# Experts of a hierarchical MoE: gate-up of the next pair ahead of down of this one, row gathers three pairs ahead, range clears, norm parameters and attention weights issued later

## The chip, the cores and the metric

The kernel runs on one core of a Trainium2 chip. The metric is the device time of one execution in microseconds (us), the median of repeated runs. Engines are named as the profile names them: PE is TensorE's matmul, PEld its weight load, DVE VectorE, ACT ScalarE, POOL GpSimd, SP SyncE, which only issues DMAs here.

## What is computed

One inference step of two layers over 320 tokens (256 of a prompt, 8 x 8 of samples), width 1024. Layer 0 mixes tokens with a Mamba-2 scan, layer 1 with latent attention. Behind each mixer come a LayerNorm, a mixture of 32 experts of which each token takes two, and a second LayerNorm. The part that matters here:

```python
def hier_moe(x, router, router_bias, w_gate, w_up, w_down):
    aff = sigmoid(x @ router)                       # (n, 32)
    grp  = best group of 8 experts by the sum of its two best scores
    eidx = the two best experts inside grp
    wts  = aff[eidx] / sum(aff[eidx])
    for every expert e:
        h    = silu(x @ w_gate[e]) * (x @ w_up[e])  # 1024 -> 256
        out += gate[:, e] * (h @ w_down[e])         # 256 -> 1024
```

All is in float32. The reference runs every expert over every token and weights by zero; the kernel runs every expert over the tokens that chose it.

## The kernel before, in words

`expert_layer` is called once per layer. A prologue normalises X, turns it, computes the router's logits and picks, and makes one list of row numbers per pair of experts. Then comes a loop over windows: in one window each expert takes up to 64 tokens. With this data there is one window in each layer.

Inside a window the 32 experts go in 16 pairs (PAIRS). A pair's 128 rows of x are gathered by POOL from DRAM into `xs` (two buffers; a part of the tile XT, so the trace calls it XT). PE turns them (`turn`, L1055), ACT and DVE scale them out of PSUM into `xsT` (`rows_in`: four tiles by ACT at L1139, four by DVE at L1377). `gate_up` (L1069) is 16 matmuls of 512 columns into PSUM bank GU; the trace counts each float32 matmul twice, so 32. ACT takes the silu (L1145), DVE the product with the up half into `hid` (L1384, tile `work`). `turn_hidden` (L1079) turns `hid` on PE, DVE copies the result into `hT` (L1386), `down` (L1094) multiplies it by w_down, ACT and DVE copy the two halves into `ys` (`rows_out`, L1151 and L1392), and POOL scatters `ys` to `y_dram` (L1194). `idle_work` (L996) are matmuls of constants into an unused bank, whose result nobody reads.

The order of all this is written out by hand, engine by engine, as one list for each; semaphores (`gu_done`, `h_done`, `ht_copied`, `d_done`, `turned` and others) tie the lists together. An engine takes its list in order. On PE a pair j is: idle_work, gate_up(j), turn(j+1), turn_hidden(j), down(j). On DVE it is: the product for j, the copy into hT for j (both in `hidden(j)`), rows_in(j+1), rows_out(j). On POOL it is gather(j+2), scatter(j).

Expert weights stream through six slots of 3 MB, that is three pairs (RING = 6; four slots in `ring`, two in `hi`). SP issues an expert's gate and up weights (L204, 2 MB) and its down weights (L209, 1 MB) apart, on one queue: for pair j it waits for gate_up(j-3), then for down(j-3). Ahead of this loop SP waits for `x_scaled` (DVE has multiplied X by its norm parameters) and loads the next norm parameters into `lnp` (L962).

At a window's end POOL waits for the last scatters and for the four other engines, clears 28 semaphores one at a time (L1214) and lets all go on (`meet`). Then ACT and SP read y_dram back (L1169, L982), six loads into `hi`; in layer 0 SP goes on at once to `load_attention`, which issues the attention weights (w_dqkv, w_uq, w_ukT, w_uv and w_o, 11.5 MB). DVE adds the rows into X (L1422, L1426) and the second LayerNorm follows. In layer 0 the attention phase then begins with PE's product with w_dqkv (L1534).

Of the kernel before, what the change touches and what calls it, by code (L numbers as in the profile page):

```python
# [53 lines left out]
PAIRS = EXPERTS // 2  # L54
# [73 lines left out]
def credit(eng, *sems, by=1):  # L128


    for s in sems:
        eng.sem_inc(s, by)


def program(nc, a, o):
    ctx = ExitStack()
    with ctx:
# [7 lines left out]
        POOLS, turn = (free[:PHASE_SEMS], free[PHASE_SEMS:]), [0]  # L145
# [56 lines left out]
        def load_gate_up(sp, layer, i, slot):  # L202

            sp.dma_start(slot[:, 0:2 * KD * FF],  # L204
                         a["experts"][layer * EXPERTS + i][:, 0:2 * KD * FF]).then_inc(gate_up_in[i % RING], 16)
# [606 lines left out]
        def expert_layer(layer, afterwards):  # L812


            with ExitStack() as st:
# [39 lines left out]
                def slot(i):  # L855
                    return ring[:, i % RING, :] if i % RING < 4 else hi[:, i % RING - 4, :]
# [97 lines left out]
                @block.sync  # L954
                def _(sp):
                    for t in range(NT):
                        sp.wait_ge(norm_set, t + 1)
                        sp.dma_start(x_dram[OFF[t]:OFF[t] + ROWS[t], :], X[0:ROWS[t], t, :]).then_inc(x_out, 16)
                    for i in (4, 5):
                        first_expert(sp, layer, i, slot(i))  # L960
                    sp.wait_ge(x_scaled, 1)
                    sp.dma_start(lnp[:, :, :], a["ln"][2 * layer + 1]).then_inc(ln_in, 16)  # L962
                    n_windows = sp.alloc_register(f"windows_sp{layer}")
                    with sp.Fori(0, n_windows) as w:
                        for j in range(3, PAIRS):
                            sp.wait_ge(gu_done, j - 2)
                            for i in (2 * j, 2 * j + 1):
                                load_gate_up(sp, layer, i, slot(i))
                            sp.wait_ge(d_done, j - 2)
                            for i in (2 * j, 2 * j + 1):  # L970
                                load_down(sp, layer, i, slot(i))
                        sp.wait_ge(d_done, PAIRS)
                        found = load_windows(sp)
                        sp.reg_mov(n_windows, found)
                        sp.sem_inc(arrived, 1)
                        meet(sp, w)
                        with sp.If(w + 1 < found):
                            for i in range(RING):
                                first_expert(sp, layer, i, slot(i))
                    for t in range(NT):  # L980
                        r, row = ROWS[t], TOK + OFF[t]
                        sp.dma_start(places[NT + t][0:r, :], y_dram[row:row + r, :]).then_inc(got_in[NT + t], 16)  # L982
                    if afterwards:
                        afterwards(sp)
                    else:
                        for t in range(NT):
                            sp.wait_ge(norm_set, NT + t + 1)
                            sp.dma_start(o["y"][0:ROWS[t], t, :], X[0:ROWS[t], t, :]).then_inc(stored, 16)
                        sp.wait_ge(stored, 16 * NT)

                @block.tensor
                def _(pe):
# [107 lines left out]
                    with pe.Fori(0, n_windows) as w:  # L1100
                        slot_map()
                        idle_work(4, 7)
                        turn(w, 0)
                        for j in range(PAIRS):
                            if j:
                                idle_work(2, MAP)
                            gate_up(j)
                            if j + 1 < PAIRS:
                                turn(w, j + 1)
                            turn_hidden(j)  # L1110
                            down(j)
                        pe.reg_mov(n_windows, load_windows(pe))
                        pe.wait_ge(d_done, PAIRS)
                        pe.sem_inc(arrived, 1)
                        meet(pe, w)
# [9 lines left out]
                def _(act):  # L1125
# [28 lines left out]
                    with act.Fori(0, n_windows) as w:  # L1154
                        act.activation(spare[:, :], eps[:, 0:1], ACT.Silu)
                        rows_in(0)
                        for j in range(PAIRS):
                            silu(j)
                            if j + 1 < PAIRS:
                                rows_in(j + 1)  # L1160
                            rows_out(w, j)
                        act.reg_mov(n_windows, load_windows(act))
                        act.wait_ge(y_act, PAIRS)
                        act.sem_inc(arrived, 1)
                        meet(act, w)
# [13 lines left out]
                def _(pool):  # L1179
# [19 lines left out]
                    n_windows = pool.alloc_register(f"windows_pool{layer}")  # L1199
                    with pool.Fori(0, n_windows) as w:  # L1200
                        pool.wait_ge(index_set, 1)
                        gather(0)
                        gather(1)
                        for j in range(PAIRS):
                            if j + 2 < PAIRS:
                                gather(j + 2)
                            scatter(j)
                        pool.reg_mov(n_windows, load_windows(pool))
                        for p in range(2):
                            pool.wait_ge(ys_out[p], PER_WINDOW * (w + 1))  # L1210
                            pool.sem_inc(passed, 1)
                        pool.wait_ge(arrived, 4)
                        for done in in_window + gate_up_in + down_in:
                            pool.sem_clear(done)  # L1214
                        pool.sem_inc(go, 1)

                @block.vector
                def _(v):
# [162 lines left out]
                    def hidden(j):  # L1381
                        p = j % 2
                        v.wait_ge(silu_done, j + 1)
                        v.tensor_tensor(hid[:, p, :], sg[:, p, :], ps[:, GU[p], FF:2 * FF], ALU.mult).then_inc(h_done, 1)  # L1384
                        v.wait_ge(ht_done, j + 1)
                        v.tensor_copy(hT[:, p, :, :], ps[:, HT, 0:2 * P].rearrange("p (f s) -> p f s", f=2)).then_inc(ht_copied, 1)  # L1386

# [7 lines left out]
                    with v.Fori(0, n_windows) as w:  # L1395
# [5 lines left out]
                        with v.If(w < 1):  # L1401
                            once = Tally(dve)
                            once.loop(step.base + step.n)
                            combine_weights(once)
                            residual(once)
                        for j in range(PAIRS):
                            hidden(j)
                            if j + 1 < PAIRS:
                                rows_in(j + 1)
                            rows_out(w, j)  # L1410
                        v.reg_mov(n_windows, load_windows(v))
                        v.wait_ge(y_dve, PAIRS)
# [713 lines left out]
```

## Time and profile before

| | us |
|---|---|
| median of 3 runs | 1524.8 (1515.41 to 1526.96) |
| the profiled execution | 1522.77 |
| its span | 1520.9 |
| PE busy | 1308.3 (86%) |
| DVE busy | 457.9 (30%) |
| ACT busy | 240.5 (16%) |
| POOL busy | 130.9 (9%) |

DMA moved 309.36 MB. The page is read from its tables by slices of the span: the two stretches of experts, about 617 to 841 us and 1265 to 1487 us, show PE at nine tenths or more and the DMA engines at nine tenths or more together, with the granted TensorE clock at its full 2.4 GHz. A busy PE there includes idle_work.

### The profile page before, as it was taken

Reading aid. Unit: us, or ns where it says so; the run is one execution under the profiler, and the core shown is the slowest. Engines: PE = TensorE matmul, PEld = TensorE weight load, DVE = VectorE, ACT = ScalarE, POOL = GpSimd, SP = SyncE. Lnnn points to the kernel's source line nnn. Section 1 sums busy time; section 2 is a strip of 40 time slices with the busy share of each in tenths; the row PEclk is TensorE's granted clock in tenths of the full one; section 3 lists DMA queues with packets and bytes.
Section 4 is the critical chain, followed back from the end, with each engine's and each line's share of the span. In section 5 each row is a group of like instructions: output and inputs, shape, how many; then the busy total and the mean of one; then the engine's idle time right before and its main releaser. Section 6 shows DMA issues by size and latency. Waiting matters only on the chain. (4 is left out here: it accounts for less than half of the span.)

```text
span 1520.9 us, 14906 instructions
## 1 busy us (share of the span) xinstructions
PE 1308.3 (86%) x5208; PEld 702.9 (46%) x5208; DVE 457.9 (30%) x1209; ACT 240.5 (16%) x570; POOL 130.9 (9%) x191
## 2 busy tenths in 40 slices
PE   7999956669996999999999389779998989999991
PEld 4777745456663335333333245545565353333330
DVE  0057744543334005322121522222210053211214
ACT  0100122110002003111111213221111031111111
POOL 0000013330000000111111000000000001111110
PEclk9999968655557998999999689597766989999996
DMA  5333450002322337799997730513524267999973
GB/s 231 117 111 110 184 212 1 28 1 83 131 90 101 124 125 292 303 421 425 423 422 314 263 140 0 149 39 100 143 69 193 97 279 310 420 424 423 422 308 108
DMA packets 53199, 309.36 MB, mean 203 GB/s; under 512 B 12754, under 2 KB 17746, under 8 KB 31250
## 3 DMA queue, kind: packets, MB, share of 16 engines
q1 hardware_dynamic: 43186, 295.42, 49.0%
q0 software_dynamic: 9216, 10.51, 2.0%
q10 hardware_dynamic: 736, 2.62, 0.5%
q8 instruction: 37, 0.61, 0.2%
q14 instruction: 24, 0.20, 0.0%
HBM read 300.61 MB, written 30.97 MB: 218 GB/s over the span
## 5 line engine op out<-in xcount | busy, mean ns | idle before, releaser
L287 PE MATMUL ps<-XT,ring 128*128 128x320 f32 x640 | 175.5, 438 | 11.2 <-DMA ring<-in_w_in 11.2
L1069 PE MATMUL ps<-ring,xsT 128*64 128x512 f32 x704 | 157.6, 600 | 4.0 <-ACT xsT L1139 3.0
L287 PEld LDWEIGHTS ps<-XT,ring 128*128 128x128 f32 x640 | 123.2, 193 | 63.0 <-issue 13.4
L1069 PEld LDWEIGHTS ps<-ring,xsT 128*64 128x64 f32 x704 | 50.4, 138 | 107.6 <-issue 104.1
L996 PE MATMUL ps<-C 128*128 128x512 f32 x184 | 94.8, 648 | 0.0
L1384 DVE TENSOR_TENSOR work<-work,ps 128x256 f32<-128x256 f32 x32 | 13.5, 420 | 260.3 <-ACT work L1145 260.3
L1094 PE MATMUL ps<-ring,hT 128*64 128x512 f32 x352 | 80.4, 598 | 11.4 <-DVE hT L1386 11.4
L807 PE MATMUL ps<-ring,zT 128*128 128x512 f32 (+1 forms) x192 | 87.8, 605 | 0.0
L1069 PE MATMUL ps<-hi,xsT 128*64 128x512 f32 x320 | 70.9, 595 | 0.0
L1194 POOL DMA_INDIRECT y_dram<-ys,index x32 | 32.2, 1007 | 401.9 <-DVE ys L1392 401.9
L1186 POOL DMA_INDIRECT XT<-x_dram,index x32 | 32.6, 1019 | 333.3 <-DVE index L1330 319.9
L996 PEld LDWEIGHTS ps<-C 128*128 128x128 f32 x184 | 34.0, 202 | 53.9 <-issue 53.8
L706 PE MATMUL ps<-ring,Bm 64*128 64x512 f32 x64 | 57.5, 1077 | 0.0
L807 PEld LDWEIGHTS ps<-ring,zT 128*128 128x128 f32 (+1 forms) x192 | 30.5, 172 | 56.8 <-issue 56.6
L1145 ACT ACTIVATE work<-ps 128x256 f32<-128x256 f32 x32 | 12.3, 384 | 266.8 <-PE ps L1069 266.8
L1139 ACT ACTIVATE xsT<-ps,gb 128x128 f32<-128x128 f32 x128 | 48.1, 455 | 39.2 <-PE ps L1055 39.2
L515 PE MATMUL ps<-seg,ring 128*64 128x128 f32 (+1 forms) x192 | 21.3, 343 | 37.4 <-DVE seg L574 37.4
L1239 DVE SCALAR_TENSOR_TENSOR X<-X,ps 128x1024 f32<-128x1024 f32 (+1 forms) x6 | 7.3, 1211 | 147.0 <-PEq L744 79.1
L1094 PEld LDWEIGHTS ps<-ring,hT 128*64 128x64 f32 x352 | 23.3, 136 | 54.3 <-issue 37.7
L1392 DVE COPY ys<-ps 128x512 f32<-128x512 f32 x32 | 22.1, 691 | 83.6 <-PE ps L1094 83.6
L1377 DVE TENSOR_SCALAR xsT<-ps,gb 128x128 f32<-128x128 f32 x128 | 43.5, 401 | 9.3 <-PE ps L1055 9.3
L1069 PEld LDWEIGHTS ps<-hi,xsT 128*64 128x64 f32 x320 | 22.5, 137 | 47.2 <-issue 47.2
(292 smaller groups left out, 1687.2 us busy)
## 6 DMA issues: line engine op xcount, KB each, us to landing
ring<-in_experts SPq DMA_DIRECT2D x44, 2048.0 KB, 21.7
ring<-in_experts SPq DMA_DIRECT2D x44, 1024.0 KB, 21.8
hi<-in_experts SPq DMA_DIRECT2D x20, 2048.0 KB, 22.0
ring<-in_w_in SPq DMA_DIRECT2D x10, 2048.0 KB, 8.0
hi<-in_experts SPq DMA_DIRECT2D x20, 1024.0 KB, 23.2
ring<-in_latent SPq DMA_DIRECT2D x48, 256.0 KB, 2.9
ring<-in_w_out SPq DMA_DIRECT2D x4, 2048.0 KB, 12.6
ring<-in_state SPq DMA_DIRECT2D x4, 1024.0 KB, 6.9
```

What stands on the lines that cost most here:

```text
L287: mm = pe.matmul(ps[:, q, 0:TOK], ring[:, u, k * 512 + q * P:k * 512 + (q + 1) * P], XT[:, k, :], start=(k == 0), stop=(k == KD - 1))
L515: mm = pe.matmul(out, xdt[0:r, h * HP:(h + 1) * HP], seg[0:r, u % 2, j, 0:r], start=True, stop=not carried)
L706: pe.matmul(ps[:, UP[g], :], Bm[:, b % 2, g * STATE:(g + 1) * STATE], xdtw[0:64, g * 512:(g + 1) * 512], start=True, stop=True).then_inc(u ...
L807: mm = pe.matmul(ps[0:ROWS[t], 2 * t + n, :], zT[:, blk, OFF[t]:OFF[t] + ROWS[t]], ring[:, blk // 4, at:at + 512], start=(blk == 0), stop= ...
L996: pe.matmul(ps[:, bank, :], ident, C[:, 0:512], start=True, stop=True)
L1069: mm = pe.matmul(ps[e * SLOTS:(e + 1) * SLOTS, GU[p], :].rearrange("p (g f) -> p g f", g=2), xsT[:, p, k, e * SLOTS:(e + 1) * SLOTS], w[:, ...
L1094: mm = pe.matmul(ps[e * SLOTS:(e + 1) * SLOTS, YB[m], :], hT[:, p, f, e * SLOTS:(e + 1) * SLOTS], slot(2 * j + e)[:, at:at + 512], start=( ...
L1139: ins = act.activation(xsT[:, j % 2, k, :], ps[:, TP[0], k * P:(k + 1) * P], ACT.Identity, bias=gb[:, 0, 1, k:k + 1], scale=gb[:, 0, 0, k: ...
L1186: pool.indirect_dma_start(out=xs[:, j % 2, :], out_offset=None, in_=x_dram, in_offset=bass.IndirectOffsetOnAxis(ap=index[:, 0, j:j + 1], a ...
L1194: pool.indirect_dma_start(out=y_dram, out_offset=bass.IndirectOffsetOnAxis(ap=index[:, 1, j:j + 1], axis=0), in_=ys[:, j % 2, :], in_offse ...
L1377: ins = v.tensor_scalar(xsT[:, j % 2, k, :], ps[:, TP[k // 4], k % 4 * P:(k % 4 + 1) * P], gb[:, 0, 0, k:k + 1], gb[:, 0, 1, k:k + 1], ALU ...
L1392: v.tensor_copy(ys[:, j % 2, 512:D], ps[:, YB[1], :]).then_inc(y_dve, 1)
```

## The change

- On PE, gate_up(0) and turn(1) stand ahead of the loop. In the loop, for each j: idle_work, gate_up(j+1), turn(j+2), turn_hidden(j), down(j).
- On ACT: silu(j+1), rows_in(j+2), rows_out(j).
- On DVE, `hidden` is split: hidden(j+1) (the product), rows_in(j+2), hidden_turned(j) (the copy into hT), rows_out(j).
- On POOL: three gathers at first, then gather(j+3), scatter(j).
- On SP: the gate-up weights of pair j are issued ahead of the down weights of pair j-1, and the norm parameters behind the gate-up weights of pair 3.
- The 28 single clears become two range clears, of 16 and of 12 semaphores.
- In layer 0, SP waits for all six loads of y_dram before it issues the attention weights.

```diff
@@ SP
-                    sp.wait_ge(x_scaled, 1)
-                    sp.dma_start(lnp[:, :, :], a["ln"][2 * layer + 1]).then_inc(ln_in, 16)
...
-                        for j in range(3, PAIRS):
-                            sp.wait_ge(gu_done, j - 2)
-                            for i in (2 * j, 2 * j + 1):
-                                load_gate_up(sp, layer, i, slot(i))
-                            sp.wait_ge(d_done, j - 2)
-                            for i in (2 * j, 2 * j + 1):
-                                load_down(sp, layer, i, slot(i))
+                        def stream(sp, first, last):
+
+                            for j in range(first, last):
+                                if j < PAIRS:
+                                    sp.wait_ge(gu_done, j - 2)
+                                    for i in (2 * j, 2 * j + 1):
+                                        load_gate_up(sp, layer, i, slot(i))
+                                if j > 3:
+                                    sp.wait_ge(d_done, j - 3)
+                                    for i in (2 * j - 2, 2 * j - 1):
+                                        load_down(sp, layer, i, slot(i))
+
+                        stream(sp, 3, 4)
+                        with sp.If(w < 1):
+                            sp.wait_ge(x_scaled, 1)
+                            sp.dma_start(lnp[:, :, :], a["ln"][2 * layer + 1]).then_inc(ln_in, 16)
+                        stream(sp, 4, PAIRS + 1)
...
                     if afterwards:
+                        for got in got_in:
+                            sp.wait_ge(got, 16)
                         afterwards(sp)
@@ PE
                         turn(w, 0)
+                        gate_up(0)
+                        turn(w, 1)
                         for j in range(PAIRS):
-                            if j:
+                            if j + 1 < PAIRS:
                                 idle_work(2, MAP)
-                            gate_up(j)
-                            if j + 1 < PAIRS:
-                                turn(w, j + 1)
+                                gate_up(j + 1)
+                            if j + 2 < PAIRS:
+                                turn(w, j + 2)
                             turn_hidden(j)
                             down(j)
@@ ACT
                         rows_in(0)
+                        silu(0)
+                        rows_in(1)
                         for j in range(PAIRS):
-                            silu(j)
                             if j + 1 < PAIRS:
-                                rows_in(j + 1)
+                                silu(j + 1)
+                            if j + 2 < PAIRS:
+                                rows_in(j + 2)
                             rows_out(w, j)
@@ POOL
-                        gather(0)
-                        gather(1)
+                        for j in range(3):
+                            gather(j)
                         for j in range(PAIRS):
-                            if j + 2 < PAIRS:
-                                gather(j + 2)
+                            if j + 3 < PAIRS:
+                                gather(j + 3)
                             scatter(j)
...
-                        for done in in_window + gate_up_in + down_in:
-                            pool.sem_clear(done)
+                        for group in (in_window, gate_up_in + down_in):
+                            pool.sem_clear(consecutive(group))
@@ DVE
                         v.tensor_tensor(hid[:, p, :], sg[:, p, :], ps[:, GU[p], FF:2 * FF], ALU.mult).then_inc(h_done, 1)
+
+                    def hidden_turned(j):
+                        p = j % 2
                         v.wait_ge(ht_done, j + 1)
                         v.tensor_copy(hT[:, p, :, :], ps[:, HT, 0:2 * P].rearrange("p (f s) -> p f s", f=2)).then_inc(ht_copied, 1)
...
+                        hidden(0)
+                        rows_in(1)
                         for j in range(PAIRS):
-                            hidden(j)
                             if j + 1 < PAIRS:
-                                rows_in(j + 1)
+                                hidden(j + 1)
+                            if j + 2 < PAIRS:
+                                rows_in(j + 2)
+                            hidden_turned(j)
                             rows_out(w, j)
```

The order of PE's instructions, from turn(0) of a window on, before (C in an input is the constant of a turn or of idle_work):

```order
L1055 MATMUL ps<-C,XT 128x128 x8
L1069 MATMUL ps<-ring,xsT 64x512 x16
L1055 MATMUL ps<-C,XT 128x128 x8
L1079 MATMUL ps<-C,work 128x128 x2
L1094 MATMUL ps<-ring,hT 64x512 x8
L996 MATMUL ps<-C 128x512 x2
L1069 MATMUL ps<-ring,xsT 64x512 x16
```

And of the change (L1072 is turn, L1086 gate_up, L1096 turn_hidden, L1111 down, L1013 idle_work):

```order
L1072 MATMUL ps<-C,XT 128x128 x8
L1086 MATMUL ps<-ring,xsT 64x512 x16
L1072 MATMUL ps<-C,XT 128x128 x8
L1013 MATMUL ps<-C 128x512 x2
L1086 MATMUL ps<-ring,xsT 64x512 x16
L1065 REGISTER_ALU
L1072 MATMUL ps<-C,XT 128x128 x8
L1096 MATMUL ps<-C,work 128x128 x2
L1111 MATMUL ps<-ring,hT 64x512 x8
L1013 MATMUL ps<-C 128x512 x2
```

The second gate_up has moved ahead of the first turn_hidden and down; a gate_up and a turn now stand between a pair's own gate_up and its turn_hidden.

DVE's instructions from the first pair's product on, before:

```order
L1384 TENSOR_TENSOR work<-work,ps 128x256
L1386 COPY hT<-ps 128x256
L1377 TENSOR_SCALAR xsT<-ps,gb 128x128 x4
L1392 COPY ys<-ps 128x512
L1384 TENSOR_TENSOR work<-work,ps 128x256
```

And of the change (L1406 is the product, L1399 rows_in, L1411 the copy into hT, L1417 rows_out):

```order
L1406 TENSOR_TENSOR work<-work,ps 128x256
L1399 TENSOR_SCALAR xsT<-ps,gb 128x128 x4
L1406 TENSOR_TENSOR work<-work,ps 128x256
L1399 TENSOR_SCALAR xsT<-ps,gb 128x128 x4
L1411 COPY hT<-ps 128x256
L1417 COPY ys<-ps 128x512
L1406 TENSOR_TENSOR work<-work,ps 128x256
```

The copy into hT stood right behind the product and ahead of rows_in; now the four instructions of rows_in for the pair after the next stand between the product and the copy.

SP's DMAs from the last expert of the prologue on, before (L204 gate-up weights, L209 down weights, two experts each):

```order
L209 DMA hi<-in_experts 128x2048
L962 DMA lnp<-in_ln 128x2048
L964 UNCONDITIONAL_BRANCH
L204 DMA ring<-in_experts 128x4096 x2
L209 DMA ring<-in_experts 128x2048 x2
L204 DMA ring<-in_experts 128x4096 x2
L209 DMA ring<-in_experts 128x2048 x2
```

And of the change (L211 gate-up weights, L216 down weights, L985 the norm parameters):

```order
L216 DMA hi<-in_experts 128x2048
L969 UNCONDITIONAL_BRANCH
L211 DMA ring<-in_experts 128x4096 x2
L983 COMPARE_AND_BRANCH
L985 DMA lnp<-in_ln 128x2048
L983 UNCONDITIONAL_BRANCH
L211 DMA ring<-in_experts 128x4096 x2
L216 DMA ring<-in_experts 128x2048 x2
```

The norm parameters moved behind the first two gate-up loads, and each pair's down loads behind the next pair's gate-up loads.

## Rows read from the trace of the kernel before

**Rows 1.** Chain of waits, one pair of layer 1: start us, us, what

```profile
1337.08 1.02 PE ps L1055 x8
1338.10 0.37 PE ps L1079 x2
1338.49 0.44 DVE hT L1386
1338.97 3.65 PE ps L1094 x16
1342.62 1.91 PE ps L996 x4
1344.54 7.02 PE ps L1069 x32
```

**Rows 2.** Timeline of the same pair, DVE: start us, us, instruction, idle before

```profile
1337.54 0.42 DVE L1384 TENSOR_TENSOR work<-work,ps 128x256 f32<-128x256 f32 x1 [8.56 <-ACT work L1145]
1338.49 0.42 DVE L1386 COPY hT<-ps 128x256 f32<-128x256 f32 x1 [0.53 <-PE ps L1079]
1338.83 1.36 DVE L1377 TENSOR_SCALAR xsT<-ps,gb 128x128 f32<-128x128 f32 x4
1342.67 0.69 DVE L1392 COPY ys<-ps 128x512 f32<-128x512 f32 x1 [2.48 <-PE ps L1094]
```

**Rows 3.** Stretch: us, PE PEld DVE ACT POOL busy, PEclk, DMA share, GB/s

```profile
1300.00:1320.00 20.00, 19.48 (x87) 6.83 (x87) 2.83 (x8) 2.48 (x6) 4.05 (x4) 1.00 1.01 424
```

**Rows 4.** Page, queue of the gathers and scatters, and the most frequent weight load

```profile
q0 software_dynamic: 9216, 10.51, 2.0%
...
ring<-in_experts SPq DMA_DIRECT2D x44, 2048.0 KB, 21.7
```

**Rows 5.** Timeline of PE, last pair of layer 0, and last down of layer 1

```profile
828.75 7.09 PE L1069 MATMUL ps<-ring,xsT 128*64 128x512 f32 x32 [1.01 <-DMA ring<-in_experts]
...
837.72 3.65 PE L1094 MATMUL ps<-ring,hT 128*64 128x512 f32 x16 [0.52 <-DVE hT L1386]
...
1483.78 3.65 PE L1094 MATMUL ps<-ring,hT 128*64 128x512 f32 x16 [0.52 <-DVE hT L1386]
```

**Rows 6.** Timeline, first pair of layer 1

```profile
1253.30 1.09 PE L1055 MATMUL ps<-C,XT 128*128 128x128 f32 x8 [0.62 <-DMA XT<-x_dram,index]
1254.43 1.37 DVE L1377 TENSOR_SCALAR xsT<-ps,gb 128x128 f32<-128x128 f32 x4 [4.53 <-PE ps L1055]
...
1255.90 8.78 PE L1069 MATMUL ps<-ring,xsT 128*64 128x512 f32 x32 [1.51 <-ACT xsT L1139]
```

**Rows 7.** Timeline, first pair of layer 0

```profile
609.92 7.09 PE L1069 MATMUL ps<-ring,xsT 128*64 128x512 f32 x32 [1.51 <-ACT xsT L1139]
...
614.58 3.49 DVE L1369 SCALAR_TENSOR_TENSOR X<-lnp,X 128x1024 f32<-128x1024 f32 x3
...
618.46 0.44 PE L1079 MATMUL ps<-C,work 128*128 128x128 f32 x2 [0.42 <-DVE work L1384]
```

**Rows 8.** Single clears (chain, first and last), then by line; a phase's range clear

```profile
1491.70 0.04 POOLq L1214
...
1493.61 0.05 POOLq L1214
...
L1214 POOLq EVENT_SEMAPHORE_RANGE_CLEAR  x56: 37/44/44, 845.6 to 1493.6; - x56
...
L815 POOLq EVENT_SEMAPHORE_RANGE_CLEAR  x2: 281/282/282, 870.3 to 1520.7; - x2
```

**Rows 9.** DMA issues, us to landing: layer 0 (two), layer 1; attention's first matmul

```profile
hi<-y_dram SPq DMA_DIRECT2D x1, 256.0 KB, 10.8
ring<-in_w_dqkv SPq DMA_DIRECT2D x1, 2816.0 KB, 16.7
...
hi<-y_dram SPq DMA_DIRECT2D x1, 256.0 KB, 8.5
...
869.76 2.93 PE L1534 MATMUL ps<-ring,XT 128*128 128x512 f32 x4 [2.06 <-PEq L815]
```

More of the change, by code:

```diff
@@ L132, in credit, with consecutive @@
         eng.sem_inc(s, by)
+def consecutive(sems):
+    numbers = range(sems[0].num, sems[0].num + len(sems))
+    assert [s.num for s in sems] == list(numbers)
+    return numbers
 def program(nc, a, o):
```

## The prediction

> **What bounds it now.** I read the chain of waits first. In both stretches of experts it runs through PE pair after pair, and nothing stands in it but PE and one copy by DVE: after a gate-up ends (call that moment T, here 1337.08) come turn 1.02, turn_hidden 0.37, the copy into hT 0.44, down 3.65, idle_work 1.91, the next gate-up 7.02 [rows 1]. The next gate-up ends at 1351.56 = T + 14.48 (the row's start plus its length), and down starts at T + 1.89. Of these 1.89 us PE waits about 0.5, for the copy. The timeline of DVE says where the 0.5 comes from: the product at T + 0.46, the copy only once PE has turned it, and rows_in after the copy, where nobody waits for it until the next gate-up [rows 2].
>
> The stretch view then shows the second bound close by: the DMA engines are busy all the time, at 424 GB/s [rows 3]. A pair's weights are 2 x (2048 + 1024) KB = 6.29 MB, and gathers and scatters move 10.51 MB in 32 pairs, 0.33 MB each [rows 4]. 6.62 MB at 424 GB/s are 15.6 us, more than PE's 14.48. So the stream of weights falls behind PE by about 1.1 us per pair and lives on the lead of its three pairs of slots; in layer 0 the last gate-up already waits 1.01 us for it [rows 5]. PE could not run this loop much faster even if nothing else held it.
>
> **The loop after the change.** The product of pair j and its turn are now behind a whole gate-up and no longer wait. But the copy into hT, on which down(j) waits, stands on DVE behind rows_in(j+2), and rows_in(j+2) waits for turn(j+2), which PE does only after gate_up(j+1). Counted from that gate-up's end T, from rows of before:
> - product(j+1): T + 0.46 to T + 0.88 [rows 2].
> - turn(j+2) ends at T + 1.02 [rows 1]; DVE takes up a turned tile 0.04 after the turn's end (1253.30 + 1.09 against 1254.43) [rows 6]: rows_in from T + 1.06, 1.36 long.
> - the next DVE instruction starts 0.08 before the one ahead ends (1338.49 + 0.42 against 1338.83) [rows 2]: copy from T + 2.34 to T + 2.76.
> - down starts 0.06 after the copy (1338.91 against 1338.97) [rows 1, 2]: T + 2.82.
>
> PE itself is done with turn and turn_hidden at T + 1.39, so it now stands still for 1.43 us a pair instead of 0.5. Down starts 0.93 later than before, and the pair takes 14.48 + 0.93 = 15.41 us.
>
> That DVE does not take the ready copy ahead of rows_in is seen in layer 0's first pair: the residual (L1369) runs from 614.58 to 618.07 and PE waits 0.42 us for a product that stands behind it [rows 7]. The page "TensorE: Matmul & The Clock Gate" of the Trainium skill (section "Architectural detail: the array is 16× 32×32, not 1× 128×128") has ScalarE and VectorE as strict first-in first-out and only TensorE pulling work ahead; by it the copy waits behind rows_in every time and the sum below stands, and without it this would be the third rival's time.
>
> **A window as a whole**, from the end of gate_up(0) to the end of down(15). Before: layer 1 from 1264.68 [rows 6] to 1483.78 + 3.65 = 1487.43 [rows 5], 222.75 us; layer 0 from 609.92 + 7.02 = 616.94 [rows 7] to 841.37 [rows 5], 224.43 us. After:
> - turn(1), idle_work and gate_up(1) come at once: 1.02 + 1.91 + 7.02 = 9.95 [rows 1]. The DVE chain for gate_up(1) (product, rows_in) is short enough for layer 0 too: residual to 618.07, product 0.42, rows_in 1.36 less overlaps, 619.7, against 619.87 when idle_work ends.
> - fourteen steps to the end of gate_up(15): 14 x 15.41 = 215.74.
> - the tail. There is no turn and no rows_in: product to T + 0.88, copy for pair 14 to T + 1.28, down(14) from T + 1.34 to T + 4.99. The copy for pair 15 stands on DVE behind rows_out(14), 0.69 [rows 2]: it ends at T + 6.06, down(15) runs to T + 9.77.
>
> 235.46 in each layer: +12.7 in layer 1, +11.0 in layer 0, together **+23.7**.
>
> Do the weights keep up? In layer 0 the last gate-up's weights landed at 828.75 [rows 5]; the new PE reaches that gate-up at 616.94 + 9.95 + 215.74 - 7.02 = 835.6, 6.9 later. Slots come free up to 5.7 us later than before (for pair 15: 9.95 + 11 x 15.41 against 12 x 14.48), but a load takes 21.7 us to land [rows 4] where its pair's 4.2 MB need 9.9 at 424 GB/s, so some 12 us of other loads are queued ahead and cover it. The norm parameters' 1 MB only swap places with a load. No wait: 0. The gathers three ahead are issued behind the same scatter and used as long after it as before, about 1.5 pairs: 0.
>
> **Range clears.** At each window's end, all engines wait while POOL clears: 28 steps from 1491.70 to 1493.66, 0.07 each [rows 8]. Two remain. One costs at least a single one's step, 0.07, and at most a phase's wide one, 0.28 plus 0.03 between [rows 8]: gain 1.34 to 1.82. I take 1.6 per layer, **-3.2**; the tail behind waits for nothing else.
>
> **Attention weights later.** In layer 0 the y_dram loads share the DMA engines with them: SP's last one takes 10.8 us to land, in layer 1, alone, 8.5 [rows 9]. That bounds the gain at 2.3. Below: the weights are issued about 8 us later, and w_dqkv took 16.7 us behind the others [rows 9]; without them ahead its 2.9 MB take 6.8 at 424 GB/s, about 9 with the way to the queue and back, so it lands roughly when it did, some 3 us ahead of the matmul that wants it (849.3 + 16.7 = 866.0 against 869.76 [rows 9]), but that start comes earlier too: loss up to 1. I take a gain of 1.0, nearer the middle: **-1.0**.
>
> **Sum** against the profiled execution's 1522.8: + 23.7 - 3.2 - 1.0 = **1542.3**, +19.5 or 1.3%. That execution was 2.0 below the median of 1524.8, over which 1542.3 is 1.15%.
>
> **Rivals.**
> - *The clock falls in the new gaps.* A gap of 1.43 behind 1.4 us of turns comes 28 times. At the start of layer 1 gaps of 0.62 and 1.51 around a turn are followed by a gate-up of 8.78 instead of 7.09, part of it at 1.2 GHz: 1.7 us [rows 6]. For it speaks "A second HAM failure mode: psum-queue depth-cycling" in the same page of the Trainium skill: frequent short idles between groups of matmuls make the clock swing. Against it: layer 0 has the same gap of 1.51 and keeps 7.09 [rows 7]. Price if every gap did it: 28 x 1.7 = 48, so 1590. It decides from about six falls on.
> - *The copy is not behind rows_in.* If DVE took it at once, down starts as before, a pair takes 14.48, and the weights set the end: the last gate-up not before 211.8 us after gate_up(0) (828.75 - 616.94), plus 7.02 and the tail 9.77, 228.6: +4.2 and +5.9, less 4.2, 1528.7. Against it: the order of DVE and the wait in layer 0's first pair [rows 7].
> - *The wait vanishes as the order of PE suggests*: copy done by T + 1.39, PE never idle, a pair 14.0. 28 x 1.41 = 39.5 less than the forecast: 1502.8, faster. It would need the copy to start before T + 0.97, ahead even of the turn that rows_in waits for, and 6.62 MB per 14.0 us, 473 GB/s, where the row has 424 [rows 3].
>
> **Chances.** The forecast 0.78 (its own range 1533 to 1552: 0.3 us either way per pair is 8 us), of which I put 0.63 above one per cent and 0.15 within; about one per cent is what a measurement of this kernel can tell from none. Clock 0.08, slower. The copy in time 0.10, within. No wait 0.04, faster. Slower 0.71, same 0.25, faster 0.04. The range takes in 1528 at one end; at the other the forecast with one or two falls of the clock and no gain at the tails, 1556.
>
> **What would show it.** On PE, 1.4 us idle ahead of down, released by the copy into hT, which starts 1.28 after rows_in; gate-ups 15.4 apart; no wait for the product; granted clock 1.00 in both stretches; no wait of gate-up for weights, and landings shorter than 21.7; windows of 235 us; 1.6 us less between the last scatter and the y_dram loads. It is wrong if gate-ups stand 14.5 or less apart, or if down's wait is released by a DMA.

## The result and the profile after

| | before | after |
|---|---|---|
| median, first measurement | 1522.0 us (4 runs) | 1551.6 us (4 runs, 1537.8 to 1563.0) |
| ratio, with 95% interval | | 1.0162 (1.0121 to 1.0204) |
| the same kernel measured again | 1520.6 us (15 runs) | 1546.7 us (6 runs), 1.0192 (1.0149 to 1.0234) |
| profiled execution | 1522.8 us | 1550.1 us |
| its span | 1520.9 us | 1548.2 us |

The ratios compare executions in the usual state and leave out a few in a slower one, among them that of 1563.0 us. The change makes the kernel slower by 1.6 to 1.9%. The page of the profile after, first part (busy us, share, instructions):

```profile
PE 1313.0 (85%) x5208; PEld 709.8 (46%) x5208; DVE 457.7 (30%) x1209; ACT 240.6 (16%) x570; POOL 130.8 (8%) x191
```

DVE, ACT and POOL are as busy as before to 0.2 us. PE's 4.7 us more are not more work, the count of matmuls is the same; sample attention, which comes up below, has 7.1 us more at a lower clock. What the change did is in the waits. The chain of waits of the profile after, one pair of layer 1, answers to [rows 1]:

```profile
1322.65 1.04 PE ps L1072 x8
1323.69 0.03 issue
1323.72 1.36 DVE xsT L1399 x4
1325.08 0.34 DVE hT L1411
1325.42 0.04 issue
1325.47 3.65 PE ps L1111 x16
1329.12 1.92 PE ps L1013 x4
1331.04 7.02 PE ps L1086 x32
```

Before, the chain went from turn over turn_hidden to the copy. Now rows_in (L1399, 1.36) is a link of it, on an engine that is 30% busy. The timeline of the same pair, PE and DVE:

```profile
1322.58 1.10 PE L1072 MATMUL ps<-C,XT 128*128 128x128 f32 x8
...
1323.12 0.42 DVE L1406 TENSOR_TENSOR work<-work,ps 128x256 f32<-128x256 f32 x1 [8.66 <-ACT work L1164]
...
1323.51 0.38 PE L1096 MATMUL ps<-C,work 128*128 128x128 f32 x2
1323.72 1.36 DVE L1399 TENSOR_SCALAR xsT<-ps,gb 128x128 f32<-128x128 f32 x4 [0.18 <-PE ps L1072]
1325.00 0.42 DVE L1411 COPY hT<-ps 128x256 f32<-128x256 f32 x1
```

turn_hidden (L1096) is over at 1323.89. Its result could be copied from there; DVE starts the copy at 1325.00, 1.28 after rows_in began and with no idle time of its own. With T = 1322.65 the copy starts at T + 2.35 and down at T + 2.82.

What PE waited for in the stretch of layer 0 (us, times, longest):

```profile
PE ps L1111 <- DVE hT L1411: 23.8, 16, 1.6
PE ps L1086 <- ACT xsT L1158: 1.5, 1, 1.5
PE ps L1072 <- DMA XT<-x_dram,index: 0.8, 1, 0.8
```

The wait ahead of down is the only one inside the loop, and no gate-up waits for weights. The stretch view answers to [rows 3]:

```profile
1300.00:1320.00 20.00, 18.42 (x85) 6.58 (x86) 2.81 (x7) 2.48 (x6) 3.91 (x4) 1.00 1.00 424
```

PE 18.42 us of 20 instead of 19.48, the granted clock at its full level through the gaps, the DMA engines as full as before. The timeline of PE has the ends of both windows:

```profile
613.17 7.09 PE L1086 MATMUL ps<-ring,xsT 128*64 128x512 f32 x32 [1.50 <-ACT xsT L1158]
...
851.86 3.65 PE L1111 MATMUL ps<-ring,hT 128*64 128x512 f32 x16 [0.84 <-DVE hT L1411]
...
1273.39 8.70 PE L1086 MATMUL ps<-ring,xsT 128*64 128x512 f32 x32 [1.51 <-ACT xsT L1158]
...
1513.59 3.65 PE L1111 MATMUL ps<-ring,hT 128*64 128x512 f32 x16 [0.84 <-DVE hT L1411]
```

From the end of gate_up(0) to the end of down(15) that is 235.3 us in layer 0 and 235.2 in layer 1, with gate-ups 15.40 apart. Laid out by stage, the 27.3 us of the two spans are (gate_up(0) of each layer stands between two rows):

| stage, from timelines | before | after | difference |
|---|---|---|---|
| start to the first gate_up(0), code not touched | 609.9 | 613.2 | +3.3 |
| window of layer 0 | 224.4 | 235.3 | +10.9 |
| its end to the first y_dram load | 6.24 | 4.70 | -1.5 |
| from there to attention's first matmul | 22.15 | 21.51 | -0.6 |
| attention, to gate_up(0) of layer 1, not touched | 386.1 | 391.7 | +5.5 |
| window of layer 1 | 222.8 | 235.2 | +12.4 |
| its end to the first y_dram load | 6.48 | 4.75 | -1.7 |
| from there to the end, not touched | 27.0 | 26.2 | -0.8 |

The parts that the change touches give 19.4 us of the 27.3; 7.9 lie in code that it doesn't touch. The last row is 25.9 to 27.3 in all twelve profiles, whatever the kernel.

### The profile page after: what moved, and what is told of

Same layout as the page of the kernel before. It is cut to its first block and busy times, and to the rows that moved or that the text cites. A ratio compares the mean times of both kernels' runs of the same rounds, so it can differ in the third digit from the quotient of the medians.

```text
span 1548.2 us, 14859 instructions
## 1 busy us (share of the span) xinstructions
PE 1313.0 (85%) x5208; PEld 709.8 (46%) x5208; DVE 457.7 (30%) x1209; ACT 240.6 (16%) x570; POOL 130.8 (8%) x191
## 5 line engine op out<-in xcount | busy, mean ns | idle before, releaser
L1086 PE MATMUL ps<-ring,xsT 128*64 128x512 f32 x704 | 157.5, 600 | 3.0 <-ACT xsT L1158 3.0
L1111 PE MATMUL ps<-ring,hT 128*64 128x512 f32 x352 | 80.4, 599 | 33.1 <-DVE hT L1411 33.1
L1086 PEld LDWEIGHTS ps<-ring,xsT 128*64 128x64 f32 x704 | 50.2, 138 | 106.7 <-issue 101.7
L1013 PE MATMUL ps<-C 128*128 128x512 f32 x184 | 94.4, 646 | 0.0
L1406 DVE TENSOR_TENSOR work<-work,ps 128x256 f32<-128x256 f32 x32 | 13.5, 421 | 257.7 <-ACT work L1164 257.7
L1086 PE MATMUL ps<-hi,xsT 128*64 128x512 f32 x320 | 70.9, 596 | 0.0
L1111 PEld LDWEIGHTS ps<-ring,hT 128*64 128x64 f32 x352 | 23.3, 137 | 76.1 <-DVE hT L1411 38.4
L1417 DVE COPY ys<-ps 128x512 f32<-128x512 f32 x32 | 22.1, 691 | 121.5 <-PE ps L1111 121.5
L1013 PEld LDWEIGHTS ps<-C 128*128 128x128 f32 x184 | 34.1, 202 | 52.1 <-issue 51.9
L1164 ACT ACTIVATE work<-ps 128x256 f32<-128x256 f32 x32 | 12.3, 384 | 264.5 <-PE ps L1086 264.5
L1111 PE MATMUL ps<-hi,hT 128*64 128x512 f32 x160 | 36.5, 599 | 14.4 <-DVE hT L1411 14.4
L1399 DVE TENSOR_SCALAR xsT<-ps,gb 128x128 f32<-128x128 f32 x128 | 43.7, 403 | 14.6 <-PE ps L1072 14.6
## 6 DMA issues: line engine op xcount, KB each, us to landing
ring<-in_experts SPq DMA_DIRECT2D x44, 2048.0 KB, 16.1
```

The costliest lines, as they stand in the source:

```text
L1013: pe.matmul(ps[:, bank, :], ident, C[:, 0:512], start=True, stop=True)
L1086: mm = pe.matmul(ps[e * SLOTS:(e + 1) * SLOTS, GU[p], :].rearrange("p (g f) -> p g f", g=2), xsT[:, p, k, e * SLOTS:(e + 1) * SLOTS], w[:, ...
L1111: mm = pe.matmul(ps[e * SLOTS:(e + 1) * SLOTS, YB[m], :], hT[:, p, f, e * SLOTS:(e + 1) * SLOTS], slot(2 * j + e)[:, at:at + 512], start=( ...
L1399: ins = v.tensor_scalar(xsT[:, j % 2, k, :], ps[:, TP[k // 4], k % 4 * P:(k % 4 + 1) * P], gb[:, 0, 0, k:k + 1], gb[:, 0, 1, k:k + 1], ALU ...
L1417: v.tensor_copy(ys[:, j % 2, 512:D], ps[:, YB[1], :]).then_inc(y_dve, 1)
```

## Experiments

Each window below is measured like those above, in layer 0 and layer 1.

**The copy put ahead of rows_in.** The changed kernel with one line moved on DVE:

```diff
                             if j + 1 < PAIRS:
                                 hidden(j + 1)
+                            hidden_turned(j)
                             if j + 2 < PAIRS:
                                 rows_in(j + 2)
-                            hidden_turned(j)
                             rows_out(w, j)
```

> The changed kernel with one thing undone: on VectorE the copy into hT for pair j stands ahead of rows_in(j+2) again. Theory A (the copy is late because it stands behind rows_in): TensorE's wait ahead of down falls from 1.57 to about 0.5 us, gate-ups stand 14.5 us apart instead of 15.40, and the window is then set by the stream of weights, the last gate-up not before 211.8 us after the first one's end: 228 to 229 us instead of 235.3 in each window. Time about 1.004 of the kernel before. Theory B (the order of gate-up ahead of down costs by itself, through slots that come free later or the longer tail): the windows stay at 233 us or more.

Measured: 0.9986 (0.9946 to 1.0025) of the kernel before, median 1521.6 us; windows 221.8 and 221.8; gate-ups 14.34 apart. Timeline of one pair:

```profile
1334.36 0.42 DVE L1406 TENSOR_TENSOR work<-work,ps 128x256 f32<-128x256 f32 x1 [8.66 <-ACT work L1164]
...
1335.18 0.42 DVE L1411 COPY hT<-ps 128x256 f32<-128x256 f32 x1 [0.39 <-PE ps L1096]
1335.52 1.36 DVE L1399 TENSOR_SCALAR xsT<-ps,gb 128x128 f32<-128x128 f32 x4
1335.66 3.65 PE L1111 MATMUL ps<-ring,hT 128*64 128x512 f32 x16 [0.52 <-DVE hT L1411]
```

The wait of 1.57 is 0.52 again and the whole loss is gone: theory A. Two numbers were off. A pair is 14.34, shorter than before, because turn_hidden no longer waits for its product (0.15 us a pair in the kernel before). And the last gate-up starts 204.9 us after the end of the first one, where I had put the floor of the weight stream at 211.8.

**The copy put behind rows_in, in the kernel before.** `hidden` is split as in the change, everything else stays:

```diff
                             hidden(j)
                             if j + 1 < PAIRS:
                                 rows_in(j + 1)
+                            hidden_turned(j)
                             rows_out(w, j)
```

> The kernel before with one thing done: on VectorE rows_in(j+1) stands ahead of the copy into hT for pair j; TensorE's order, the gathers and the stream are those of before. Theory A: down waits about 1.45 us in 15 pairs, gate-ups 15.4 apart, windows of 236.7 us in both layers instead of 224.4 and 222.8, time about 1.017. Theory B: the windows stay at 222 to 225 us and the time at 1.00.

Measured: 1.0227 (1.0176 to 1.0279), windows 236.9 and 236.6, gate-ups 15.40 apart. Timeline:

```profile
1332.16 1.37 DVE L1377 TENSOR_SCALAR xsT<-ps,gb 128x128 f32<-128x128 f32 x4 [0.18 <-PE ps L1055]
1333.44 0.41 DVE L1389 COPY hT<-ps 128x256 f32<-128x256 f32 x1
...
1333.91 3.65 PE L1094 MATMUL ps<-ring,hT 128*64 128x512 f32 x16 [1.43 <-DVE hT L1389]
```

This kernel has nothing of the change but the place of one copy, and its windows are 12.4 and 13.8 us longer. With the first experiment it settles the cause: DVE's order makes the loss in the windows, alone and fully, and gate-up ahead of down does not.

**Nothing left between gate-up and down.** The changed kernel with pair j's turn and copy done before gate_up(j+1):

```diff
@@ PE
                             if j + 1 < PAIRS:
                                 idle_work(2, MAP)
+                            turn_hidden(j)
+                            if j + 1 < PAIRS:
                                 gate_up(j + 1)
                             if j + 2 < PAIRS:
                                 turn(w, j + 2)
-                            turn_hidden(j)
                             down(j)
@@ DVE
+                            hidden_turned(j)
                             if j + 1 < PAIRS:
                                 hidden(j + 1)
                             if j + 2 < PAIRS:
                                 rows_in(j + 2)
-                            hidden_turned(j)
                             rows_out(w, j)
```

> The changed kernel with turn_hidden(j) ahead of gate_up(j+1) on TensorE and the copy for j ahead of the product for j+1 on VectorE, so that nothing of pair j is left to do between gate_up(j+1) and down(j) but a turn. If TensorE alone set the loop, a pair would take 13.97 us and a window 214 us. Theory A with the stream of weights as the floor (6.62 MB a pair at 424 GB/s are 15.6 us, against a lead of three pairs of slots): gate-ups wait for weights in the later pairs, the last one starts about 211 us after the first one's end, windows of 227 us, time 1.002 of before. Rival: the stream goes faster when slots come free earlier, windows below 220 us, time below 0.99.

Measured: **0.9934 (0.9911 to 0.9957)**, median 1511.4 us, windows 220.5 and 220.6: faster than both kernels. Timeline of PE, late in layer 0:

```profile
792.13 7.09 PE L1086 MATMUL ps<-ring,xsT 128*64 128x512 f32 x32 [2.24 <-DMA ring<-in_experts]
799.15 1.09 PE L1072 MATMUL ps<-C,XT 128*128 128x128 f32 x8
800.17 3.65 PE L1111 MATMUL ps<-ring,hT 128*64 128x512 f32 x16
...
805.58 0.38 PE L1096 MATMUL ps<-C,work 128*128 128x128 f32 x2
808.31 8.73 PE L1086 MATMUL ps<-hi,xsT 128*64 128x512 f32 x32 [2.35 <-DMA hi<-in_experts]
```

Down follows turn with no wait. A pair takes 13.76 us for nine pairs, and then gate-ups wait for weights, 16.1 apart. The last one starts 205.1 after the first one's end, as in the first experiment, whose TensorE is 0.6 us a pair slower: the two kernels meet at the same floor. My forecast of 227 us had the right mechanism and a floor some 6 us too late.

**Is that floor the stream?** The same kernel without the idle matmuls of the loop (`idle_work(2, MAP)` left out), and the same kernel with half of each down weight:

```diff
-            sp.dma_start(slot[:, 2 * KD * FF:WEXP],
-                         a["experts"][layer * EXPERTS + i][:, 2 * KD * FF:WEXP]).then_inc(down_in[i % RING], 16)
+            end = WEXP if i < RING else WEXP - D
+            sp.dma_start(slot[:, 2 * KD * FF:end],
+                         a["experts"][layer * EXPERTS + i][:, 2 * KD * FF:end]).then_inc(down_in[i % RING], 16)
```

> The kernel of e3_turn_early without the four idle matmuls (1.9 us) of each pair in the loop. If the stream of weights is the floor of e3 (its last gate-up starts 205.1 us after the first one's end, and the same 204.9 in e1, whose TensorE is 0.6 us a pair slower), this does not move: last gate-up at 205, windows 220.5, with waits for weights of some 4 us a pair from an earlier pair on, time as e3, 0.993. Rival: TensorE still sets the loop and the window falls towards 205 us; or the clock falls in the longer waits and the window grows to 222 or more.

> The kernel of e3_turn_early with only half of each down weight loaded from pair 3 on (the other half of the slot keeps old values, so this part of the output is other). 5.24 + 0.33 MB a pair at 424 GB/s are 13.1 us, less than TensorE's 13.76. Stream as floor: all waits for weights go, gate-ups 13.76 apart to the end, last gate-up 195.6 us after the first one's end, windows of 211 us. Rival: if the waits of e3 come from the release of slots and not from the rate, they stay and the window stays near 220.

Without the idle matmuls: 0.9940 (0.9914 to 0.9965), windows 220.6 and 220.5, last gate-up at 205.2 and 205.1. 1.8 us less work for TensorE in every pair moved nothing; the time went into waits (layer 0's stretch), and in some gate-ups behind them into a lower clock (8.5 to 10.1 us for 7.09):

```profile
PE ps L1086 <- DMA ring<-in_experts: 12.4, 6, 2.6
PE ps L1086 <- DMA hi<-in_experts: 12.0, 3, 4.0
```

With half of the down weights: gate-ups 13.76 apart to the last one, which starts at 195.6, windows 211.0 and 211.0, no wait for weights. A pair then moves 5.57 MB instead of 6.62, and the forecast of 211 was met. The bytes are the floor. (The whole time of this kernel, 1513.1 us in one run, says little: its sample attention took 158.6 us at a mean granted clock of 0.62, against 140.2 at 0.70 in the kernel before. Its attention also works on other numbers; whether that matters was not tried.)

**The gathers two pairs ahead**, as before the change, in the changed kernel:

```diff
-                        for j in range(3):
-                            gather(j)
+                        gather(0)
+                        gather(1)
                         for j in range(PAIRS):
-                            if j + 3 < PAIRS:
-                                gather(j + 3)
+                            if j + 2 < PAIRS:
+                                gather(j + 2)
                             scatter(j)
```

> The changed kernel with the row gathers two pairs ahead, as before. The gather for pair j+2 is issued some 1.5 us after down(j-1) ends, and turn(j+2) comes 1.9 + 7.0 us after that end, where a gather takes some 13 us to land in a full stream: turn waits 3 to 6 us a pair, gate-ups 18 to 21 apart, windows of 275 to 320 us, slower by 80 us or more in all. Rival: the gather lands sooner where the stream has gaps, and nothing changes (15.40 and 235.3).

Measured: 1634.7 us (one run), windows 276.9 and 277.5. The shape is not the one forecast: pairs alternate between 15.4 and about 22 us. A long one, on PE:

```profile
684.84 1.09 PE L1072 MATMUL ps<-C,XT 128*128 128x128 f32 x8 [2.85 <-DMA XT<-x_dram,index]
685.77 0.38 PE L1096 MATMUL ps<-C,work 128*128 128x128 f32 x2
687.73 6.66 PE L1111 MATMUL ps<-ring,hT 128*64 128x512 f32 x16 [1.58 <-DVE hT L1411]
```

Turn waits 2.85 us for its rows, then the copy for 1.58 more, and after both down takes 6.66 instead of 3.65, with the granted clock near half, 1.2 GHz (columns as in [rows 3]):

```profile
688.00:694.00 6.00, 6.00 (x16) 1.44 (x14) 0.00 (x0) 0.00 (x0) 0.00 (x0) 0.51 0.92 388
```

So the third gather ahead is needed once gate-up runs ahead, and what its lack costs is about half wait and half clock (2.85 and 3.01 us of the 5.9 that this pair takes beyond 15.4). This is one run. Why every second pair is spared was not tried; a gather lands in 6.2 us there (median), against 12.3 in the changed kernel.

**The order of the stream.** The kernel with turn and copy early, with SP's order of before, and the kernel before with SP's order of the change:

```diff
-                            for j in range(first, last):
-                                if j < PAIRS:
-                                    sp.wait_ge(gu_done, j - 2)
-                                    for i in (2 * j, 2 * j + 1):
-                                        load_gate_up(sp, layer, i, slot(i))
-                                if j > 3:
-                                    sp.wait_ge(d_done, j - 3)
-                                    for i in (2 * j - 2, 2 * j - 1):
-                                        load_down(sp, layer, i, slot(i))
+                            for j in range(first, min(last, PAIRS)):
+                                sp.wait_ge(gu_done, j - 2)
+                                for i in (2 * j, 2 * j + 1):
+                                    load_gate_up(sp, layer, i, slot(i))
+                                sp.wait_ge(d_done, j - 2)
+                                for i in (2 * j, 2 * j + 1):
+                                    load_down(sp, layer, i, slot(i))
```

> The kernel of e3_turn_early with SyncE's order of before: the down weights of pair j behind the gate-up weights of pair j, instead of behind those of pair j+1. If the stream is the floor, the last gate-up's weights now come behind one pair of down weights more (2.1 MB, 5 us): it starts at 210 us after the first one's end instead of 205.1, windows of 225 to 227 us instead of 220.5, time about 1.002 of before. Rival: the order of the loads does not matter as long as the bytes are the same, windows 220.5.

> The kernel before with only SyncE's order of the change. TensorE there does down(14) ahead of gate_up(15), but its weights now come behind those of gate_up(15), some 5 us after them: if the stream is near its floor, down waits for weights in the last pairs and the windows grow from 224.4 and 222.8 to about 226. Rival: the order is free of cost, layer 0's wait of 1.0 us for gate-up weights goes and the windows are 223.4 and 222.8.

Both are worse than forecast. With the old order under the new TensorE order: 1.0121 (1.0057 to 1.0186), windows 229.8 and 229.9, last gate-up at 214.5 and 214.6. SP shows 4 us of the 9:

```profile
618.74 0.80 SPq L211 DMA_DIRECT2D ring<-in_experts  x2
633.33 0.81 SPq L216 DMA_DIRECT2D ring<-in_experts  x2
```

Gate-up weights of 4.2 MB take 9.9 us at 424 GB/s, and SP stands for 14.6 at the wait for down(0), which now comes late: the stream runs dry for some 4 us at its start (41 GB/s between 630 and 634 us). The other 5 fit the 2.1 MB of down weights ahead of the last gate-up's, 5.0 us at 424 GB/s; the two parts were not tried apart. With the new order under the old TensorE order (one run, 1538.7 us): windows 230.6 and 230.8, and down waits in several of the late pairs:

```profile
814.52 3.65 PE L1096 MATMUL ps<-ring,hT 128*64 128x512 f32 x16 [2.07 <-issue]
```

The profile names no releaser there; of down's conditions the copies were long done, which leaves its weights. In three cases the down behind such a wait took 5.3 to 5.4 us instead of 3.65. Of the two orders of the stream, each order of TensorE wants its own, and the other one costs 6 to 9 us a window.

**The tails alone.** The kernel before with the two range clears and the later attention weights:

```diff
-                        for done in in_window + gate_up_in + down_in:
-                            pool.sem_clear(done)
+                        for group in (in_window, gate_up_in + down_in):
+                            pool.sem_clear(consecutive(group))
@@ SP
                     if afterwards:
+                        for got in got_in:
+                            sp.wait_ge(got, 16)
                         afterwards(sp)
```

> The kernel before with only two parts of the change: two range clears for 28 single ones, and the attention weights issued behind the six loads of y_dram. Windows unchanged (224.4 and 222.8). From the end of the last down to the y_dram loads 1.5 us less in each layer; from there to attention's first matmul 0.7 us less (21.5 instead of 22.15), w_dqkv landing in 10.6 us instead of 16.7. Together 3.7 us, 0.25%, less than the timing can tell. Rival for the second part: no gain beyond the spread of the landings.

Measured: 0.9975 (0.9944 to 1.0007), windows 224.4 and 222.8 as before. From the end of down to the y_dram loads 4.70 and 4.75 us, as in the changed kernel. The four clears, by line (ns min, median, max):

```profile
L1223 POOLq EVENT_SEMAPHORE_RANGE_CLEAR  x4: 90/102/113, 845.1 to 1495.2; - x4
```

The attention weights are another matter: from the y_dram loads to attention's first matmul 22.12 us, as before. That stretch was 20.9 to 22.5 in the eight other profiles of kernels with this part, and 22.15, 21.61 and 21.81 in the three without it. It brings nothing that stands out of that spread.

**The changed kernel again.**

> The changed kernel once more, unaltered, for its spread and a second profile. The windows are the same to 0.1 us (235.3 and 235.2). Theory: the 8 us by which the first measurement lies above the sum of the steps come from the attention stages, which the change does not touch and whose time goes with the granted clock: sample attention at 140.2 us with 83 us at half clock or at 147.4 us with 98, in kernels of either loop. Then the ratio stays between 1.011 and 1.021, and the profile shows one of these two. Rival: a third cause tied to the change; then the profile has sample attention at 147 in every copy of it.

Measured: 1.0192 (1.0149 to 1.0234), windows 235.3 and 235.2. The stretch of sample attention in the kernel before, then in the first profile of the changed one (columns as in [rows 3]):

```profile
1018.50:1158.70 140.20, 129.88 (x504) 78.37 (x505) 24.21 (x64) 20.08 (x64) 4.91 (x21) 0.70 0.30 85
```

```profile
1029.40:1176.70 147.30, 137.01 (x504) 83.34 (x505) 24.19 (x64) 20.08 (x64) 4.88 (x21) 0.67 0.28 81
```

The same instructions, the same DVE and ACT time, and 7.1 us more of PE at a mean granted clock of 0.67 instead of 0.70. The first 94 us of the stage are alike in both (PE 90.06 us, clock 0.73); all of the difference lies behind them. The second profile has 147.3 too. Over the profiles it is 140 in the kernel before, in the two with turn and copy done early (with and without idle matmuls) and in the one with only SP's new order; 147 in the changed kernel twice, in both kernels with the copy moved and in the one with the tails alone, whose loop is that of before; 150 in the one with two gathers ahead and in the one with SP's old order.

So the rival stands halfway. What makes the slow sample attention is the clock and not the loop's order, since the tails kernel has it with the old loop and the early-turn kernel lacks it with the new one. But it is no free draw either: the medians of the changed kernel (twice), of both kernels with the moved copy and of the one with SP's old order lie about 7 to 10 us above the sum of their touched stages, those of the early-turn kernels and of the tails within about 2. So the speed mostly stays with a kernel, the tails kernel excepted, whose profile has 147 while its median is at the sum. What decides it was not tried and stays open.

## Why the prediction held, and where it did not

- **The late copy**: as forecast. T + 2.82 predicted and measured, pair 15.41 against 15.40, windows 235.5 against 235.3 and 235.2, the tail in them 9.86 where 9.77 was forecast. PE's wait ahead of down is 1.57 and not 1.43: turn_hidden ends at T + 1.24 instead of T + 1.39, since it no longer waits for its product. The sum did not use that number. Moving the copy alone gives and takes the whole of it. A copy that could have been made from T + 1.24 on waited 1.1 us behind an instruction that nobody needed yet. Strict first-in first-out on VectorE, as the Trainium skill has it ("TensorE: Matmul & The Clock Gate", section "Architectural detail: the array is 16× 32×32, not 1× 128×128"), is what this trace shows.
- **Weights keep up, norm parameters and gathers cost nothing**: as forecast for the changed kernel. The median landing of the 2 MB loads fell from 21.7 to 16.1 us. But "nothing" held for the parts together: the new TensorE order wants the third gather ahead and the new order of the stream. Gathers left two pairs ahead cost 42 us a window; the old order of the stream cost 9, tried with turn and copy early. The norm parameters were not tried by themselves.
- **Range clears**: -3.2 forecast, -3.3 measured (1.54 and 1.73). One clear of 12 or 16 semaphores takes 90 to 113 ns.
- **Attention weights, -1.0**: this step failed. The last y_dram load of SP landed in 9.6 us instead of 10.8, but the stretch up to attention's first matmul, 0.6 shorter in this profile, did not gain beyond its spread. w_dqkv landed in 10.6 us, at 881.6 where that matmul started at 881.7, with nothing left of the 3 us of slack: a still later issue would probably cost, which was not tried.
- **The sum**: 1542.3 forecast, 1551.6 and 1546.7 measured, inside the range. The touched stages add 19.4 us against a forecast of 19.5. The rest of the profiled execution's excess is attention, +5.5, and what lies ahead of the first window, +3.3, less 0.8 at the end; the prediction took those stages' times from one profiled execution, and they did not stay. In the second profile of the changed kernel attention has its 5.3 again, and the first window's gate_up(0) starts at 608.7, 1.2 earlier than before.
- **The clock as a rival**: the 28 new gaps of 1.57 us never brought it down. Yet the mechanism is real a little further on: gate-up at 8.73 after a wait of 2.35 with turn and copy early, down at 6.66 after waits of 2.85 and 1.58 with two gathers ahead. The Trainium skill's section "A second HAM failure mode: psum-queue depth-cycling" (page "TensorE: Matmul & The Clock Gate") describes such swings from frequent short idles; the windows of the changed kernel held 1.00 through theirs.
- **The copy in time as a rival**: priced at 1528.7, measured at 1521.6. The mis-sized term was the stream's floor, 211.8 us taken from the kernel before, where the last gate-up's weights came behind a pair of down weights more. In the order of the change it is 205. Each window came out 6.8 us below its price, together 13.6, and the whole only 7.1, mostly because this kernel has the slow sample attention. (The prediction's remark that without first-in first-out the time would be the third rival's should name this one, the second.)
- **No wait at all as a rival**: priced at 1502.8 and discounted because the stream could not follow; the kernel with turn and copy early is that case, the stream did stop it, and it came to 1511.4.

## What to carry to other kernels

When a stage is moved ahead on one engine to hide a wait, follow every engine that serves it down its own list: the instruction that the critical engine waits for must not stand behind one that is released later, even on an engine that is 30% busy. Where a transfer stream runs near its rate, its issue order is part of the schedule and has to be changed with it; and the floor that a profile shows belongs to that order, so it must be worked out anew for another. A change of 1% can be read from the touched stages of one profile, while the whole time carries the clock of all the others.

## What the runs showed of the hardware

- Sample attention, 504 or 505 matmul records in each profile, took 140.2 to 140.3 us in four kernels, 147.1 to 147.4 in four and 150.4 in two, with nothing changed in it but the granted clock, 0.70, 0.67 and 0.65 in the mean (158.6 at 0.62 where half of the down weights was left out).
- After waits of 2.1 to 2.9 us the clock fell in some cases (gate-up 8.73 for 7.09 behind 2.35, with a granted clock of 0.50 from 808.4 to 811.6 us; down 5.35 for 3.65 behind 2.09) and not in others (7.09 behind 2.24). After 28 gaps of 1.57 in each of two profiles it never fell.
- Leaving out the idle matmuls (1.8 us a pair) of a loop that waits for weights cost nothing and gained nothing: 0.9940 against 0.9934.
